# Gathering the rows of the first two experts with the one-hot as the stationary operand

### What is the reference?

```python
def hier_moe(h, w_rg, b_rg, w_re, b_re, w_eg, w_eu, w_ed):
    hf = h.astype(jnp.float32)
    gprob = jax.nn.softmax(hf @ w_rg + b_rg, axis=-1)
    gp, gi = lax.top_k(gprob, 1)                       # one of 4 groups
    elog = jnp.einsum('nd,gde->nge', hf, w_re) + b_re
    elog = jnp.take_along_axis(elog, gi[:, :, None], axis=1)[:, 0]
    ev, ei = lax.top_k(elog, TOP_K_INNER)              # two of its 8 experts
    ew = jax.nn.softmax(ev, axis=-1) * gp
    ...
    for grp in range(N_GROUPS):
        act = silu(einsum('nd,edf->nef', h, w_eg[grp])) * einsum('nd,edf->nef', h, w_eu[grp])
        out = out + einsum('nef,efd->nd', act * combine[:, grp, :, None], w_ed[grp])
    return out
```

### Which lines change?

The fp32 gather is turned round: the one-hot is stationary and the rows move, 512 columns at a time, into the two halves of the partitions of one PSUM bank. What comes out is slot by feature; ScalarE copies it to `x_rows`, four 128x128 transposes turn it, and `x_copy` untangles the two halves. Only experts 0 and 1 are gathered so (`EXACT` is 2), and the bf16 parts are made earlier, for expert 2. `keep_warm(n)` issues n matmuls of the identity with 256 columns into a free bank.

```diff
--- before.py
+++ after.py
@@ -39,7 +39,7 @@
 ORDER = (0, 2, 1, 3, 4, 5)
 LAST = 2
 STORED = EXPERTS - LAST
-EXACT = 3
+EXACT = 2
 
 
 C_ID, C_ONES, C_MASK = 0, 128, 256
@@ -58,7 +58,7 @@
 NOWHERE = 4096
 
 TAP_GROUPS = ((1, 2), (3, 4), (5, 6, 7))
-WARM = (10, 3, 3, 2, 5, 6, 5, 3, 15, 5)
+WARM = (10, 3, 3, 2, 5, 6, 5, 3, 5, 4)
 GAMMA = [1.0 - 2.0 ** (-5.0 - h) for h in range(HEADS)]
 
 
@@ -248,6 +248,7 @@
     gate_sig = a.put("gate_sig", [128, 2, 512], F)
     a = Area(nc, spot["split"] + 2 * CH * 4, 2 * CH * 4)
     onehot32 = a.put("onehot_f32", [128, TILES, SLOTS], F)
+    x_rows = a.put("x_rows", [128, D_MODEL // 2], F)
     gsil = a.put("gate_silu", [64, FF], F)
     act_rows = a.put("act_rows", [64, FF], F)
     aT = a.put("actT", [128, FF // 128, SLOTS], F)
@@ -275,7 +276,7 @@
         "var_in root_out h1_rows h1T_psum h1T_in logT_cleared raw_gate_in gate_pe pT_hi_s pT_lo_s part_hi part_rest part_mid part_last "
         "logT_psum logT_ready logit_psum gexp_in gexp eexp_in eexp taken_ready rank_psum "
         "proj_psum proj_evac gate_sig_s pe_mul base_ready conv_out1 "
-        "values_ready onehot32_ready y_to_seen y_to_ready slots_psum slot_ready y_to_copied onehot_ready x_gathered x_ready gate_silued act_ready "
+        "values_ready onehot32_ready x_rows_psum x_rows_in y_to_seen y_to_ready slots_psum slot_ready y_to_copied onehot_ready x_gathered x_ready gate_silued act_ready "
         "act_T aT_ready y_ready y_stored y_free slots_moved more_ready "
         "y_zeroed back_ready back_psum back_T y_last_ready yg_added base_sum sum_psum final_rows y_out "
         "dve_step").split()}
@@ -657,7 +658,19 @@
         go(r1[:, 5, :], r1[:, 5, :], ACT.Exp).then_inc(ss("eexp"), 1)
         last_part(0)
 
+        def x_rows_copy(n):
+            act.wait_ge(ss("x_rows_psum"), n + 1)
+            if n:
+                act.wait_ge(ss("x_gathered"), n)
+            go(x_rows[:], ps[:, 3, :], ACT.Copy).then_inc(ss("x_rows_in"), 1)
+
         def x_copy(n):
+            if isinstance(n, int) and n < EXACT:
+                x_rows_copy(n)
+                act.wait_ge(ss("x_gathered"), n + 1)
+                go(xs[:].rearrange("p (h j) s -> p h j s", h=2), ps[:, 7, :].rearrange("p (j h s) -> p h j s", j=KT // 2, h=2),
+                   ACT.Copy).then_inc(ss("x_ready"), 1)
+                return
             act.wait_ge(ss("x_gathered"), n + 1)
             go(xs[:], ps[:, 7, :].rearrange("p (k s) -> p k s", k=KT), ACT.Copy).then_inc(ss("x_ready"), 1)
 
@@ -690,11 +703,12 @@
             x_copy(r * EXPERTS)
             if first:
                 mid_part(1)
+                last_part(1)
             gate_silu(r * EXPERTS, chunk_of(r, 0, 4))
+            if first:
+                mid_part(2)
             x_copy(r * EXPERTS + 1)
             if first:
-                last_part(1)
-                mid_part(2)
                 last_part(2)
             expert(r, 0, 1, first=True)
             expert(r, 0, 2)
@@ -1060,7 +1074,7 @@
         def pick_f32(e):
 
             if e:
-                dve.wait_ge(ss("x_gathered"), e)
+                dve.wait_ge(ss("x_rows_psum"), e)
             tt(onehot32[:], iota[:].unsqueeze(1).broadcast_to([128, TILES, SLOTS]),
                rankm[:, :, e:e + 1].broadcast_to([128, TILES, SLOTS]), ALU.is_equal).then_inc(ss("onehot32_ready"), 1)
 
@@ -1236,13 +1250,13 @@
             first = isinstance(r, int)
             if first:
                 slot_values()
+                rest(1)
             next_pick(r, 1)
-            if first:
-                rest(1)
-            glu(r * EXPERTS)
             if first:
                 rest_2(1)
                 rest(2)
+            glu(r * EXPERTS)
+            if first:
                 rest_2(2)
             next_pick(r, 2)
             for k in (1, 2):
@@ -1571,6 +1585,7 @@
                 pe.wait_ge(ss("gate_sig_s"), 4)
             gate_chunk(raw_g[:], (n + 1) % 2).then_inc(ss("gate_pe"), 1)
 
+        keep_warm(WARM[8], bank=4)
         pe.wait_ge(ss("logT_ready"), 2)
         for t in range(TILES):
             m = mm(ps[0:ROWS[t], 7, 36 * t:36 * t + 36], logT[:, 128 * t:128 * t + ROWS[t]], const[:, C_FOLD:C_FOLD + 36],
@@ -1590,10 +1605,15 @@
         def gather_f32(e):
 
             pe.wait_ge(ss("onehot32_ready"), e + 1)
-            for k in range(KT):
-                for t in range(TILES):
-                    m = mm(ps[:, 7, SLOTS * k:SLOTS * k + SLOTS], rows[0:ROWS[t], t, 128 * k:128 * k + 128], onehot32[0:ROWS[t], t, :],
+            for t in range(TILES):
+                for c in range(2):
+                    m = mm(ps[64 * c:64 * c + 64, 3, :], onehot32[0:ROWS[t], t, :], rows[0:ROWS[t], t, 512 * c:512 * c + 512],
                            start=t == 0, stop=t == TILES - 1)
+            m.then_inc(ss("x_rows_psum"), 1)
+            keep_warm(2, bank=1 if e == 0 else 4)
+            pe.wait_ge(ss("x_rows_in"), e + 1)
+            for j in range(KT // 2):
+                m = tr(ps[:, 7, 2 * SLOTS * j:2 * SLOTS * j + 2 * SLOTS], x_rows[:, 128 * j:128 * j + 128], ident)
             m.then_inc(ss("x_gathered"), 1)
 
         def gather(r, e):
@@ -1603,6 +1623,8 @@
                 pe.wait_ge(ss("onehot_ready"), e + 1)
                 slot_columns(e)
                 return
+            if isinstance(r, int) and isinstance(e, int):
+                pe.wait_ge(ss("part_last"), TILES)
             pe.wait_ge(ss("onehot_ready"), r * (EXPERTS + 1) + e + 1)
             for k in range(KT):
                 for part in range(3):
@@ -1619,6 +1641,7 @@
             m = mm(ps[0:SLOTS, 5, 0:5], triu[:, 1, 0:SLOTS], slot_none[:], start=False, stop=True)
             m.then_inc(ss("slots_psum"), 1)
 
+        keep_warm(WARM[9], bank=4)
         gather_f32(0)
 
         def landed(r, p, at):
@@ -1680,10 +1703,8 @@
                 slot_columns(0)
             gate_up(r, 0, 2, 1)
             gather(r, 1)
-            expert(r, 0, 1)
-            if first:
-                pe.wait_ge(ss("part_last"), TILES)
-            expert(r, 0, 2)
+            for k in (1, 2):
+                expert(r, 0, k)
             if first:
                 begin = 1
                 for n, end in enumerate(GATE_AT):
```

### Where does the old version spend its time?

One profiled execution on the slowest core, in us unless ns is written; L12 is line 12 of the kernel. 1 busy time (PEld: TensorE's weight loads), 2 busy tenths in 40 slices (PEclk: granted clock), 3 DMA queues, 4 the chain that ended last, 5 costly groups with the idle time before them and its releaser, 6 DMA issues.

```text
span 930.8 us, 16293 instructions
## 1 busy us (share of the span) xinstructions
PE 886.3 (95%) x6492; PEld 560.5 (60%) x6492; DVE 412.1 (44%) x779; ACT 286.9 (31%) x384; POOL 48.7 (5%) x88
## 2 busy tenths in 40 slices
PE   8999999999999999999999999999999989999984
PEld 5996777889988887565544444444444434444421
DVE  6589999899966577632111111111011101311127
ACT  5454234544238531402111113222212222222110
POOL 1200000000000000000000000000000000000000
PEclk9999999999999999967899999999999999999997
DMA  8844342242433439435799999999999999999981
GB/s 317 276 159 123 114 148 101 69 157 98 172 126 119 158 142 423 182 112 238 290 412 421 422 422 418 421 422 421 421 421 422 421 422 422 421 420 422 421 307 60
DMA packets 40524, 266.80 MB, mean 287 GB/s; under 512 B 6214, under 2 KB 6486, under 8 KB 9632
## 3 DMA queue, kind: packets, MB, share of 16 engines
q1 hardware_dynamic: 36064, 255.32, 68.7%
q0 software_dynamic: 4416, 10.86, 3.6%
HBM read 258.40 MB, written 13.09 MB: 292 GB/s over the span
## 4 chain that ended last, share of the span: by engine, by line
PE 74%; DMA 18%; DVE 4%; ACT 2%; issue 1%; SPq 1%; DVEq 0%; ACTq 0%
PE ps L1634 18%; DMA raw_x<-wstream 16%; PE ps L1645 7%; PE ps L1289 7%; PE ps L1291 7%; PE ps L1290 7%; PE ps L1610 4%; PE ps L1595 3%; PE ps L1563 3%; PE ps L1310 3%; PE ps L1326 2%; PE ps L1327 2%; PE ps L1328 2%; DMA y_gathered<-y_rows 1%; PE ps L1393 1%; PE ps L1336 1%
## 5 line engine op out<-in xcount | busy, mean ns | idle before, releaser
L1634 PE MATMUL ps<-raw_x,xs 128*64 128x512 f32 x1024 | 238.7, 607 | 15.7 <-DMA raw_x<-wstream 14.6
L1634 PEld LDWEIGHTS ps<-raw_x,xs 128*64 128x64 f32 x1024 | 79.7, 139 | 142.8 <-issue 140.1
L1645 PE MATMUL ps<-raw_x,actT 128*64 128x512 f32 x512 | 119.5, 604 | 0.0
L861 DVE SCALAR_TENSOR_TENSOR cT_sb<-uT_sb,conv_par,cT_sb 128x350 f32<-128x350 f32 x210 | 106.6, 574 | 0.6
L1206 DVE COPY actT<-ps 128x256 f32<-128x256 f32 x32 | 13.6, 424 | 210.2 <-PE ps L1652 210.2
L733 DVE TENSOR_TENSOR w_lo<-raw_dense,w_hi 128x2048 fp32r<-128x2048 f32 x40 | 92.5, 2313 | 18.7 <-ACT w_hi L484 18.6
L484 ACT ACTIVATE w_hi<-raw_dense 128x2048 fp32r<-128x2048 f32 x40 | 76.3, 1909 | 74.2 <-PE ps L1310 39.0
L1289 PE MATMUL ps<-hT_hi,w_hi 128*128 128x320 f32 x304 | 95.6, 314 | 0.2 <-issue 0.2
L1291 PE MATMUL ps<-hT_hi,w_lo 128*128 128x320 f32 x304 | 93.9, 309 | 0.0
L1290 PE MATMUL ps<-hT_lo,w_hi 128*128 128x320 f32 x304 | 93.9, 309 | 0.0
L1212 DVE SCALAR_TENSOR_TENSOR act_rows<-gate_silu,slot_weight,ps 64x512 f32<-64x512 f32 x32 | 23.7, 739 | 128.4 <-ACT gate_silu L666 128.4
(11 more groups left out here) (295 smaller groups left out, 1083.5 us busy)
## 6 DMA issues: line engine op xcount, KB each, us to landing
raw_x<-wstream SPq DMA_DIRECT2D x192, 1024.0 KB, 19.9
raw_dense<-wstream SPq DMA_DIRECT2D x42, 1024.0 KB, 4.8
raw_gate<-wstream SPq DMA_DIRECT2D x3, 1024.0 KB, 16.6
y_rows<-rows_sb POOLq DMA_DIRECT2D x10, 256.0 KB, 8.5
ln_gb<-ln POOLq DMA_DIRECT2D x2, 1024.0 KB, 7.6
y_gathered<-y_rows SPq DMA_DIRECT2D x4, 512.0 KB, 6.1
const<-consts SPq DMA_DIRECT2D x1, 1310.5 KB, 12.4
rows_sb<-x SPq DMA_DIRECT2D x2, 512.0 KB, 3.8
```

What stands on the lines that cost most here:

```text
L861: i = stt(out=cT[:, j, :], in0=src, scalar=w, in1=cT[:, j, :], op0=ALU.mult, op1=ALU.add)
L1634: m = mm(ps[rows_at, 1, :], xs[:, 4 * half + k, :], w[i][:, k, :], start=half == 0 and k == 0, stop=half == 1 and k == 3)
L1645: m = mm(ps[64 * b:64 * b + 64, 4, :], aT[:, 2 * half + k, :], w[:, k, FF * b:FF * b + FF], start=half == 0 and k == 0, stop=half == 1 and ...
```

### How fast was the old version?

| | |
|---|---|
| median of 3 runs | 931.97 us (930.53 to 932.15) |
| profiled execution | 932.97 us, span 930.8 us |
| TensorE busy | 886.3 us (95%) |
| ScalarE, VectorE busy | 286.9 us (31%), 412.1 us (44%) |
| weights by DMA (q1) | 255.32 MB, 68.7% of 16 engines' span |
| mean granted TensorE clock | 0.972 |

### What did the forecast say?

The weight stream was taken to bound the kernel from about 460 us to near the end. Gains of about 10, 4, 7 and 6 us sum to 27 us ahead of it, predicting 905 us, range 899 to 914 us.

### Faster or slower?

The edit saved 2.5% of the run time.

The changed kernel takes 908.54 us, median of 4 runs (908.33 to 910.07), against 932.06 us before: ratio 0.9754, 95% interval 0.9737 to 0.9771. The profiled execution has a span of 906.3 us, 24.5 us less than before, and a mean clock of 0.989.

A forecast was written before the change was run, and what follows sets the result against it.

The forecast's parts named there:

- The end follows the weight stream: From about 460 us to near the end: DMA share 1.02 at 426 GB/s; earlier first releases move the end by as much.
- nearly idle: Before about 460 us: weight ring full, DMA share 0.18 at 400 us, places coming free only as TensorE works through first experts.
- The forecast for the two gathers: Gathers of the first two experts, 12.59 and 9.14 us before: gives back about 10 us and net 4 us.
- the length of a turned gather: First two experts: 6 matmuls, 1.3 us; with one more ScalarE copy and four transposes about 3 us together.
- The transposes: Behind each turned gather: four transposes, at most 0.8 us, by 0.19 us for each old fp32 gather matmul.
- A wait that did not come: Behind the second gather: TensorE waits some 2 us more, ScalarE's copy standing behind a bf16 part and the first silu.
- The clock: Expert work beside the old gathers, which ran the clock to 0.50: dense 512-column matmuls keep it up, about 6 us.
- The third gather: Third expert: the 9.02 us fp32 gather becomes a bf16 gather of 2.21 us, 7 us less, its parts ready before.
- The way to the other side: First two experts: ScalarE queues, TensorE idles at clock 0.50, third gather waits; end about 936 us; slower by over 0.2%: 0.02.

### Why was the prediction right, and where it was not?

**The end follows the weight stream: right, and shown.** The argument was that the stream is saturated from some 460 us on, so that only the first releases of places in the weight ring count. The main cause of the measured gain is that the third expert begins 24.97 us sooner (429.46 us in place of 454.43 us), because the gathers ahead of it are short (12.59, 9.14 and 9.02 us before, 2.87, 2.72 and 2.21 us now) and TensorE's clock stays up (1.00, where the expert matmuls between them had 0.69 to 0.75); the stream starts so much sooner, and the last expert but one still ends 22.93 us sooner. Ahead of that the stream was not nearly idle throughout, as the forecast had it: 102 GB/s from 410 to 420 us, but 319 GB/s from 420 to 430 us. With 9.06 us of TensorE work that nothing needs added far into the stream, at 652 us, that end did not move (873.04 us against 873.43 us); with the same matmuls ahead of the first gather it moved by 8.35 us.

**Turning the first two gathers: worth about 15 us, the largest part.** With the old form of these two put back alone the kernel took 922.94 us, on a chip where the kernel before took 930.76 us: 7.8 us gained where the full change gained 23.5 us. From the first gather to the third expert it needed 15.10 us more. That holds with the warming matmuls in place; with them ahead of it the first gather in the old form took 9.79 us, without them, in the kernel before, 12.59 us. The forecast for the two gathers was a gain of 10 and 4 us besides the clock. Measured, the first `gate_up` began 6.27 us sooner, 3.73 us less than forecast, and from the second gather to the second `gate_up` there were 4.90 us less.

**The step that was mis-sized: the length of a turned gather.** A turned gather was put at 1.3 us for 6 matmuls, from 16 records of `gate_up` that take 3.43 us. But one fp32 matmul of this program stands as two records in the trace: those 16 records are 8 matmuls, the turned gather shows up as 12 records, and it takes 2.87 and 2.72 us. The transposes were put at no more than 0.8 us and took 0.45 us.

**A term that was left out: the warming matmuls.** The change adds them (`keep_warm`), and the forecast put them at nothing. Five of them ahead of the logits take 2.36 us where the wait there was 1.05 us before, so the logits start 1.31 us later; four ahead of the first gather hold it up by 0.54 us, as the one-hot is ready at 398.18 us and the gather begins at 398.72 us; two between gather and transposes take 1.06 us where the copy needs some 0.65 us. Taken away alone they left the clock at 1.00 and the timed kernel the same (907.96 us, 907.06 to 911.19). In that kernel's trace it was 45.12 us from the start of the routing products to the third expert, in place of 46.84 us, so they cost 1.72 us. Another 0.44 us lie ahead of the change: there the changed kernel's trace runs that much later than the one before, in the same code.

**A wait that did not come.** TensorE was to wait some 2 us behind the second gather, because ScalarE had a bf16 part and the first silu to do before its copy. In the trace ScalarE has ended the part at 413.13 us and stands idle 0.65 us until the gather's last matmul. Had the gather taken the 1.3 us that were forecast, the copy would have waited some 0.8 us, an estimate from these times (411.02 + 1.3 against 413.13 us), and not 2. So the wait was put too long and the gather too short, and that 4.90 us were measured for 4 forecast is luck.

**The clock: right, and it is the form that does it.** It was forecast to be worth about 6 us beside the gathers. The same matmuls took 9.63, 10.54 and 5.14 us before and take 7.25, 7.62 and 3.52 us now, 6.92 us less, at a granted clock of 1.00 in every window from 400 to 440 us, against 0.75, 0.72 and 0.69 in these three stretches before. With the old gathers put back and the warming matmuls ahead of them kept, the clock fell to 0.50 in the second half of the first gather, 4.87 of 4.89 us busy; without warming matmuls but with the turned gathers it did not fall.

**The third gather: right.** As a bf16 gather it takes 2.21 us where the fp32 gather took 9.02 us, 6.87 us less with its slot columns, for 7 forecast. The bf16 parts are ready at 416.82 us; the gather begins at 423.49 us.

**The way to the other side did not come.** It was that the parts and copies would queue up on ScalarE, that TensorE would stand idle at a clock of 0.50, and that the third gather would wait for its parts. The clock was 1.00 and the parts were ready 6.7 us ahead of that gather. Its time of 936 us does not follow from its terms either: 27 us lost on the predicted 905 us give 932 us, and 936 us would need 31.

The terms together came to 24.97 us at the third expert where 27 were forecast; of these 22.93 us reached the end of the stream, and the time fell by 23.5 us to 908.54 us, 3.5 us above the predicted time and within the range.

The change is an instance of what the Trainium skill calls swapping the stationary and the streaming operand together with column tiling ("TensorEngine Tiling (Array Packing)", When to Use Tiling), for a free dimension of 64. The trace agrees: 9.79 and 9.47 us in the old form, 2.87 and 2.72 us turned, in kernels that differ only in this form and what belongs to it. The clock has a part in that difference, as the old form ran at a mean of 0.71 and 0.76 and the turned one at 1.00. The same page of the Trainium skill says under PSUM Bottleneck that tiling speeds up TensorE but not the evacuation of PSUM; here too, each of the two ScalarE copies of a turned gather takes 0.61 us, 1.2 of the 4.91 us from the second gather to its `gate_up`.

### What carries over to other kernels?

Where a saturated stream sets the end, look at the stretch ahead of it: what freed its first buffers sooner counted nearly in full here, while 9 us of TensorE work added behind that, at 652 us, did not move the stream's end. Try a small operand (64 columns) as the stationary one and let the large one move: here that shortened the gathers and also kept the clock up for the work behind. When a price is taken from a trace, count how many records one instruction of the program leaves there.

### What did the runs show of the hardware?

TensorE's clock fell here while the engine was busy. With the old gather put back, behind warming matmuls, 48 records of fp32 matmuls with 64 moving columns, each with its own weight load, kept TensorE busy for 9.77 of 9.79 us; the granted clock was 0.92 in the first half and 0.50 in the second (1.00 is 2.4 GHz, 0.50 is 1.2 GHz). It rose again in the 512-column matmuls behind, and was 1.00 at 412 us, until it fell again inside the second gather. The turned gathers, 12 records with 512 columns and gaps for two copies, went at 1.00 (8.62 of 10 us busy without the warming matmuls). So did the bf16 gather of the third expert, 72 records with 64 columns, but it is only 2.21 us long.

Extra matmuls that the stream hid in full, up to its end, still cost 2.75 us: TensorE stopped for 1.78 us in the tail, far behind them, and ran the last `down` in 5.30 us, at a clock of 0.68, in place of 3.65 us. Why it stopped is open. A kernel made longer by work that nothing needs is thus no exact measure of a wait by its time alone; the trace up to the end of the stream is.
